# The row tiles of x are loaded by GpSimd's DMA queue in place of SyncE's

## The edit

The function that loads a row tile goes from SyncE's program to GpSimd's. The first two row tiles, whose buffers nothing else holds, now also wait until latent tiles 11 and 12 have been computed. The place of a row load in the agenda moves 1.5 us forward.

```diff
-ROW_FIRST, ROW_EVERY = 53.0, 3.9
+ROW_FIRST, ROW_EVERY, ROWS_BEHIND = 53.0, 3.9, 11
...
     for r in range(NT - SLOTS):
         time = ROW_FIRST + ROW_EVERY * r
-        add(time - 6, "load_row", r)
+        add(time - 7.5, "load_row", r)
         add(time, "row_square", r)
...
         @block.sync
-            def load_row(r):
-                if r >= ROW_SLOTS:
-                    sp.wait_ge(row_squared, r - ROW_SLOTS + 1)
-                else:
-                    sp.wait_ge(x_summed, SLOTS)
-                sp.dma_start(rows[:, r % ROW_SLOTS, :], a["x_rows"][r]).then_inc(row_here[r % ROW_SLOTS], 16)
...
         @block.gpsimd
+            def load_row(r):
+                if r >= ROW_SLOTS:
+                    pool.wait_ge(row_squared, r - ROW_SLOTS + 1)
+                else:
+                    pool.wait_ge(x_summed, SLOTS)
+                    pool.wait_ge(*banks.full(("lat", ROWS_BEHIND + r)))
+                pool.dma_start(rows[:, r % ROW_SLOTS, :], a["x_rows"][r]).then_inc(row_here[r % ROW_SLOTS], 16)
```

More of the change, by code:

```diff
@@ L699, in _ @@
             run({"load_x": lambda n: load_x(n) if n >= X_SLOTS + SLOTS else None, "load_w": load_w, "bias_store": bias_store, "bias_load": bias_load,
-                 "load_constants": load_constants, "load_row": load_row, "load_p": load_p, "load_gains": load_gains, "load_own": load_own,
+                 "load_constants": load_constants, "load_p": load_p, "load_gains": load_gains, "load_own": load_own,
                  "store": store})
@@ L800, in _ @@
             pool.dma_start(lead[:, :], a["lead"]).then_inc(sink_here, 16)
-            run({"own_rstd": own_rstd, "mask": mask, "q_rstd": q_rstd, "block_norms": block_norms,
+            run({"own_rstd": own_rstd, "mask": mask, "q_rstd": q_rstd, "load_row": load_row, "block_norms": block_norms,
                  "key_rope": key_rope, "win_normalise": win_normalise, "inv_wide": widen_inverse,
```

## The program it belongs to

```python
def rms_norm(x, g):
    xf = x.astype(jnp.float32)
    y = xf * lax.rsqrt(jnp.mean(xf * xf, axis=-1, keepdims=True) + EPS)
    return (y * g.astype(jnp.float32)).astype(x.dtype)

def reference(x, p, ...):
    ...
    u = rms_norm(h, pre_norm[i])
    z = u @ w_in[i]
    cq, ckv, kr, g_mla, q_s, k_s, v_s, g_swa = [...]
    o_mla = mla_attention(cq, ckv, kr, ...) * jax.nn.silu(g_mla)
    o_swa = swa_attention(q_s, k_s, v_s, swa_sinks[i], rel_bias) * jax.nn.silu(g_swa)
    y = jnp.concatenate([o_mla, o_swa], axis=-1) @ w_out[i]
    h = h + rms_norm(y, post_norm[i])
    e = rms_norm(p[i] @ ple_proj[i], ple_norm[i])
    h = h + jax.nn.sigmoid(h @ ple_gate[i]) * e
```

## The kernel as it stood

| | |
|---|---|
| timed runs | 256.25 us median of 3 (247.1, 256.25, 258.3) |
| profiled execution | 244.82 us, span of its slowest core 243.0 us |
| spans of the 8 cores | 237.3 to 243.0 us |
| TensorE busy | 226.5 us (93%) |
| VectorE, ScalarE busy | 174.8 us (72%), 156.4 us (64%) |
| GpSimd busy | 48.8 us (20%) |
| DMA read and written | 38.49 MB, 1.44 MB: 164 GB/s over the span |
| SyncE's queue | 39.00 MB, its packets 50.3% of 16 engines' span |
| GpSimd's queue | 0.14 MB, 0.4% |

### One profiled run, no edit

How to read it: one execution, slowest core, us unless ns; L and a number is a source line. 1 busy time by engine, 2 the same in 40 slices (tenths; PEclk the granted TensorE clock), 3 DMA queues, 4 the chain that set the end, 5 groups by cost and what they waited for, 6 DMA issues and landing times.

```text
span 243.0 us, 3988 instructions; the slowest of 8 cores (237.3 to 243.0 us)
## 1 busy us (share of the span) xinstructions
PE 226.5 (93%) x1432; PEld 207.0 (85%) x1432; DVE 174.8 (72%) x289; ACT 156.4 (64%) x339; POOL 48.8 (20%) x76
## 2 busy tenths in 40 slices
PE   6799999969999966999978999999999999999994
PEld 6699999969989965899967978898889888888883
DVE  0276599347598956766999997788775868799444
ACT  3667759269899486479894577575777553576121
POOL 5001100000239064932652000000000003140000
PEclk9799999988999996799999999999999999999999
DMA  5999699992555959474200970000271377581013
GB/s 116 296 337 280 106 340 276 354 322 90 178 220 180 319 188 321 121 183 162 90 0 0 197 282 0 3 0 1 86 303 45 104 233 225 140 301 40 0 58 117
DMA packets 17100, 40.20 MB, mean 165 GB/s; under 512 B 1936, under 2 KB 7968, under 8 KB 17076
## 3 DMA queue, kind: packets, MB, share of 16 engines
q1 hardware_dynamic: 16312, 39.00, 50.3%
q10 hardware_dynamic: 576, 0.79, 1.2%
q0 software_dynamic: 192, 0.14, 0.4%
HBM read 38.49 MB, written 1.44 MB: 164 GB/s over the span
## 4 chain that ended last, share of the span: by engine, by line
PE 73%; DVE 9%; DMA 9%; issue 5%; ACT 3%; SPq 0%; DVEq 0%
PE bank L1394 17%; PE bank L1395 17%; PE bank L1396 17%; PE bank L1418 8%; DMA x_raw<-in_xt 6%; PE bank L1431 4%; PE bank L1571 4%; DMA xs_raw<-in_xt 3%; PE bank L1496 2%; PE bank L1560 2%; PE bank L1559 2%; DVE w_lo L1055 1%; DVE bank L1256 1%; DVE wt_lo L1055 1%; DVE k_lo L1055 1%
## 5 line engine op out<-in xcount | busy, mean ns | idle before, releaser
L1394 PE MATMUL bank<-u_hi,w_hi 128*128 128x256 f32 (+1 forms) x128 | 39.8, 311 | 1.0 <-DVE w_lo L1055 1.0
L1395 PE MATMUL bank<-u_lo,w_hi 128*128 128x256 f32 (+1 forms) x128 | 39.2, 306 | 0.0
L1396 PE MATMUL bank<-u_hi,w_lo 128*128 128x256 f32 (+1 forms) x128 | 39.0, 305 | 0.0
L1394 PEld LDWEIGHTS bank<-u_hi,w_hi 128*128 128x128 f32 x128 | 25.5, 200 | 2.4 <-DVE w_lo L1055 1.5
L809 ACT ACTIVATE w_hi<-w_raw 128x1024 fp32r<-128x1024 f32 x26 | 27.0, 1051 | 0.0
L1055 DVE TENSOR_TENSOR w_lo<-w_raw,w_hi 128x1024 fp32r<-128x1024 f32 x20 | 26.5, 1336 | 0.6 <-ACT w_hi L809 0.5
L1395 PEld LDWEIGHTS bank<-u_lo,w_hi 128*128 128x128 f32 x128 | 25.4, 199 | 0.8
L1396 PEld LDWEIGHTS bank<-u_hi,w_lo 128*128 128x128 f32 x128 | 25.3, 198 | 0.9
L1431 PE MATMUL bank<-w_lat,x_hi 128*128 128x384 f32 x64 | 20.6, 381 | 2.2 <-DVE x_lo L1055 2.2
L809 ACT ACTIVATE wt_hi<-bank 128x512 fp32r<-128x512 f32 x18 | 10.6, 595 | 11.6 <-PE bank L1571 11.6
L1055 DVE TENSOR_TENSOR wt_lo<-bank,wt_hi 128x512 fp32r<-128x512 f32 x18 | 12.4, 689 | 5.1 <-ACT wt_hi L809 4.8
(11 more groups left out here) (258 smaller groups left out, 676.6 us busy)
## 6 DMA issues: line engine op xcount, KB each, us to landing
w_raw<-in_w_tiles SPq DMA_DIRECT2D x29, 512.0 KB, 5.5
x_raw<-in_xt SPq DMA_DIRECT2D x12, 512.0 KB, 8.2
rows<-in_x_rows SPq DMA_DIRECT2D x12, 512.0 KB, 5.5
xs_raw<-in_xt SPq DMA_DIRECT2D x3, 512.0 KB, 9.7
w_more_raw<-in_w_tiles SPq DMA_DIRECT2D x3, 512.0 KB, 4.5
w_spare_raw<-in_w_tiles SPq DMA_DIRECT2D x2, 512.0 KB, 3.3
x_own<-in_x_own SPq DMA_DIRECT2D x1, 1024.0 KB, 6.6
w_end_raw<-in_w_tiles SPq DMA_DIRECT2D x2, 512.0 KB, 6.3
```

The lines of the kernel that those rows point to most:

```text
L1394: nc.tensor.matmul(out, w_h, v_h, start=(first and i == 0), stop=False)
L1395: nc.tensor.matmul(out, w_h, v_l, start=False, stop=False)
L1396: ins = nc.tensor.matmul(out, w_l, v_h, start=False, stop=(last and i == len(triples) - 1))
```

## A guess before measuring

TensorE was taken as nearly gapless from 25 to 120 us, row loads affecting two places. From 247.1 us, 3.9 us back less 1.6 us lost, net 2.3 us, gave 244.8 us, range 240 to 256 us.

## On the chip

Slower: a run takes 3.0% more time than it did.

The changed kernel took 254.42 us (median of 4 runs, 252.97 to 254.95), the kernel before 246.61 to 258.3 us in its 4. The ratio is 1.0297 (95% interval 1.0223 to 1.0371): the change made the kernel about 3% slower.

A forecast was written before the change was run, and what follows sets the result against it.

The forecast's parts named there:

- The cost of the two rows: Before the last x tiles: early rows 0 and 1 take DMA bandwidth from them, one row's 0.52 MB at 330 GB/s, 1.6 us.
- Half of the wait before the window scores: TensorE's 4.3 us wait plus 3.4 us of clock, 7.7 us together; half, 3.9 us, was to come back.
- 18 x 0.19 = 3.4 us: Clock part of the window-scores place: granted clock 0.81 between 89 and 107 us, priced at 3.4 us.
- SyncE's 17.4 us of waits for rows: SyncE's queue waits 17.4 us for free row buffers, so weight loads behind start late; the change was to remove this.
- The strongest way to the other side: Both rows pass the last two x tiles: 2.2 us gap grows 3.2 us, about 252 us; slower by over 2%: 0.22.

## Looking back

### Why the prediction was wrong

The forecast was 244.8 us, slightly faster than 247.1; measured were 254.42 us, 3% slower. The upper end of the range, 256 us, held it, but the direction was wrong.

**The main cause.** The kernel became slower because the loads of row tiles 0 and 1 went ahead of the last x tile (15) at the DMA engines. Before, they stood behind it in SyncE's queue. On GpSimd's queue they no longer do: though issued 2 to 7 us later, row 0 landed ahead of the x tile on all 8 cores, row 1 on 7. As medians of 8 cores, the time from the last x tile's issue to its first use, ScalarE's copy, rose from 13.5 to 16.9 us; TensorE's idle time before latent tile 15, which is made from it, rose from 0.2 to 3.9 us. Holding those two loads back until the last x tile had come, and nothing else, brought the time to 1.0022 (0.9979 to 1.0065) of the kernel before.

The Trainium skill, "DMA: Bandwidth & Descriptors", section "Queues, rings and completion order", says that each DMA engine goes round the queues that have work for it, a packet at a time. The runs here fit that: 1.05 MB on a second queue put 3.4 us on a tile issued earlier when GpSimd issued them and 2.5 us when ScalarE did (1.0279 of the kernel before).

**The cost of the two rows, forecast at 1.6 us: mis-sized, and the step that failed; the delay came to 7.6 us.** The step was "one row, 0.52 MB at 330 GB/s, is 1.6 us". That the rows take bandwidth from the last x tile was right, but both overtook it, since it took 13.5 us to come even without them and they were issued 2 to 7 us behind it: 2 x 1.6 = 3.2 us, and the tile's way from issue to use grew by 3.4 us. With the two loads cut to an eighth of their bytes it took 13.6 us again. The sum also put at nothing what follows from a gap, though the prediction's way to a slower end counted it: latent tile 15 started 4.4 us later and then took 4.1 us in place of 2.5, at the lower clock of 1.2 GHz (granted clock 0.50 on core 0 from 60 to 65 us). By the first exponentials of the full scores the delay was 7.6 us (116.1 against 108.5 us from the copy of the own tokens' norms); from there to the end both kernels take 104.6 us. The 4.4 us are 3.4 us of queueing and about 1 us by which the last x tile was issued late in that profile, ahead of the rows; that part, and the 1.6 us by which the delay grows behind latent tile 15, are not explained.

**Half of the wait before the window scores, forecast as 3.9 us back: about 0.5 us came back, and the path was another.** TensorE's wait there was 3.6 us before, 3.1 us after, and 2.9 us with rows 0 and 1 held back, so that nothing else was disturbed; that kernel was still no faster. The step was that the wait ends with ScalarE's last copy of window queries, which stands behind a row that comes late. But in all 8 cores of each of these three profiles the window scores start 0.1 us after VectorE has made the low part of the last window queries, and 1.5 to 3.2 us after ScalarE's copy has ended. Core 2 before (its copy ended at 91.16 us):

```profile
92.52 0.88 DVE L1055 TENSOR_TENSOR q_win<-bank,q_win 64x256 fp32r<-64x256 f32 x2
...
93.50 0.44 PE L1518 MATMUL bank<-kw_hi,q_win 128*128 128x128 f32 x1 [4.28 <-issue]
```

In VectorE's order that low part stands behind the scaling of a key block, which needs GpSimd's norms, which need the square of row 5. With rows 0 and 1 held back, on core 1 (timelines of the four engines):

```profile
83.04 1.04 ACT L867 ACTIVATE rows<-rows 128x1024 f32<-128x1024 f32 x1
...
85.29 0.60 POOL L725 DMA_DIRECT2D rows<-in_x_rows  x1 [0.30 <-POOL latent L762]
85.91 0.21 POOL L734 TENSOR_TENSOR mean_x_eps<-mean_x,eps 128x3 f32<-128x3 f32 x1
...
88.69 0.69 DVE L1203 TENSOR_TENSOR latent<-latent,inv_c 128x512 f32<-128x512 f32 x1 [1.89 <-POOL inv_c L700]
...
90.55 0.88 DVE L1056 TENSOR_TENSOR q_win<-bank,q_win 64x256 fp32r<-64x256 f32 x2
...
91.52 0.30 PE L1519 MATMUL bank<-kw_hi,q_win 128*128 128x128 f32 x1 [2.54 <-issue]
...
92.50 1.06 ACT L867 ACTIVATE rows<-rows 128x1024 f32<-128x1024 f32 x1 [3.91 <-DMA rows<-in_x_rows]
```

Row 5 is squared at 83.04 us, and ScalarE did not wait for it: with the two loads held back it waits for row 5 on none of the cores, against up to 3.41 us before. That part of the forecast came about. But from the square of row 5 to the window scores it took 8.4 us, against 7.9 us before (medians). GpSimd began the norms 2.3 us after the start of that square, against 1.4 us, and the issue of a row (0.60 us here) now stands just before them in its order. ScalarE's 3.91 us wait here, for row 7, ended at 92.50 us, when the window scores had begun; it cannot have held them up. Summed over a core, ScalarE's waits for rows even rose, from 1.8 to 3.9 us. Which step of this path would shorten TensorE's wait was not tried.

The place was also priced too high: 18 x 0.19 = 3.4 us counts the low clock over TensorE's idle time as well. Over the 13.72 us that it was busy there, it is 2.6 us.

**SyncE's 17.4 us of waits for rows: no cost to begin with.** They vanished, and with rows 0 and 1 held back the time stayed the same. TensorE had not waited for the weight loads behind them: its waits for the low parts of weight tiles sum to 1.0 us before, on the slowest core, and 0.8 us with those two loads held back.

**The strongest way to the other side was right.** It said: both rows ahead of the last x tiles, a gap longer by 3.2 us, the clock low for some 2 us, nothing back at the window scores, 252 us. With the last x tile alone in place of the last two, each part came about: the gap grew by 3.7 us, latent tile 15 took 1.6 us more at the low clock, and the time was 254.42 us. It had been given too small a chance, 0.22.

### What to carry to other kernels

A load that moves to a queue of its own loses its place behind the loads of the old queue. Where the DMA engines are full, ask what is still waiting in the old queue and how soon it is needed: each byte on the new queue can put its transfer time on that load, even when it is issued later. Hold the less urgent load back on the arrival of the urgent one, not on a step of the computation that comes near it in time; and count a gap on TensorE with the slow clock behind it.

### What the runs showed of the hardware

- A second queue did not add bandwidth when the engines were full (330 GB/s with SyncE's queue at a DMA share of 0.97, 335 GB/s with GpSimd's beside it at the same share), but changed the order: 1.05 MB issued 2 to 7 us after a 0.52 MB tile put 3.4 us on it. The time was about the same whether GpSimd (1.029 of the kernel before) or ScalarE (1.0279) issued them.
- A gap of 3.9 us on TensorE came with a delay of nearly twice its length: on core 0 the granted clock behind it was 0.50, and the delay grew to 7.6 us (medians).
- Twelve issues of 512 KB took GpSimd 0.53 to 0.64 us each, 6.9 us together. With the first two held back until the last x tile had come, the kernel took 1.0022 (0.9979 to 1.0065) of the time before, so they cost nothing that can be measured.
